# Down-projection outputs scaled chunk by chunk, and one chunk of the output projection moved ahead of the last half column of the merge

## The diff under test

In the down-projection's second half VectorE now adds the two sums of squares of a chunk as soon as that chunk's squares are there, ScalarE takes each chunk's rstd right behind its square, and VectorE scales and adds a chunk behind the weighting of the next. In the merge the half projections are unchanged, but chunk 0 of the output projection (in F0 the halo rows and chunk 0) is issued ahead of the half projection of column 7, second half. VectorE's order of half merges stays as it was.

```diff
-        def w_out(ti):
-            k0, w0 = weights(ti, "wo", 0)
-            k1, w1 = weights(ti, "wo", 1)
-            for j in wo_chunks(ti):
-                pe.wait_ge(*on("mg_add", ti, 7, 1 if j in (2, 3) else 0))
+        def w_out(ti, j, w0, w1):
+            pe.wait_ge(*on("mg_add", ti, 7, 1 if j in (2, 3) else 0))
+            if j in (2, 3):
+                pe.wait_ge(*on("mg_add", ti, 6, 1))
...
-            for a in range(2):
-                for m in (6, 7):
-                    half_projections(ti, m, a, pw, (3 if a == 0 else 1) - m % 2)
-            tally.same(("w_free", pk), ("mp", ti, 7, 1))
-            w_out(ti)
+            for a, m in ((0, 6), (0, 7), (1, 6)):
+                half_projections(ti, m, a, pw, (3 if a == 0 else 1) - m % 2)
+            k0, w0 = weights(ti, "wo", 0)
+            k1, w1 = weights(ti, "wo", 1)
+            for j in wo_chunks(ti):
+                w_out(ti, j, w0, w1)
+                if j == 0:
+                    half_projections(ti, 7, 1, pw, 0)
+                    tally.same(("w_free", pk), ("mp", ti, 7, 1))
...
                 for j in DOWN_J:
                     act.wait_ge(*on("dn", ti, h, 2, j))
                     square(bank[4 * h + j], 512, Q_D + 4 * h + j, "a_ffn", ("dn_q", ti, h, j), D)
+                    if h == 1:
+                        act.wait_ge(*on("dn_s", ti, j))
+                        rstd(S_D + j, R_DN + j, 1, C_EPS, "a_ffn", "dn_r", ti, j)
...
-            act.wait_ge(*on("dn_s", ti))
-            rstd(S_D, R_DN, NJ, C_EPS, "a_ffn", "dn_r", ti)
...
+        def down_out(ti, j):
+            dve.wait_ge(*on("dn_r", ti, j))
+            dve.wait_ge(*on("dn_w", ti, 1, j))
+            for h, dw in ((0, dw0[j]), (1, dw1(j))):
+                xs = x_tok[j][:, h * 512:(h + 1) * 512]
+                STT(xs, dw, stat[:, R_DN + j:R_DN + j + 1], xs, ALU.mult, ALU.add).then_inc(*up("v_ffn", "out", ti, j))
...
-            for j in DOWN_J:
+            for i, j in enumerate(DOWN_J):
                 dve.wait_ge(*on("dn_q", ti, 1, j))
+                TT(stat[:, S_D + j:S_D + j + 1], stat[:, Q_D + j:Q_D + j + 1], stat[:, Q_D + NJ + j:Q_D + NJ + j + 1], ALU.add).then_inc(*up("v_ffn", "dn_s", ti, j))
                 TT(dw1(j), bank[4 + j], rowb[:, R_PN2 + 512:R_PN2 + 1024], ALU.mult).then_inc(*up("v_ffn", "dn_w", ti, 1, j))
-            TT(stat[:, S_D:S_D + NJ], stat[:, Q_D:Q_D + NJ], stat[:, Q_D + NJ:Q_D + 2 * NJ], ALU.add).then_inc(*up("v_ffn", "dn_s", ti))
-            dve.wait_ge(*on("dn_r", ti))
-            for j in DOWN_J:
-                dve.wait_ge(*on("dn_w", ti, 1, j))
-                for h, dw in ((0, dw0[j]), (1, dw1(j))):
-                    xs = x_tok[j][:, h * 512:(h + 1) * 512]
-                    STT(xs, dw, stat[:, R_DN + j:R_DN + j + 1], xs, ALU.mult, ALU.add).then_inc(*up("v_ffn", "out", ti, j))
+                if i > 0:
+                    down_out(ti, DOWN_J[i - 1])
+            down_out(ti, DOWN_J[-1])
```

More of the change, by code:

```diff
@@ L548, in half_projections @@
             mm.then_inc(*up("p_mix", "mp", ti, m, a))
-        def w_out(ti):
-            k0, w0 = weights(ti, "wo", 0)
-            k1, w1 = weights(ti, "wo", 1)
-            for j in wo_chunks(ti):
-                pe.wait_ge(*on("mg_add", ti, 7, 1 if j in (2, 3) else 0))
[L555 to L565, removed]
+        def w_out(ti, j, w0, w1):
+            pe.wait_ge(*on("mg_add", ti, 7, 1 if j in (2, 3) else 0))
+            if j in (2, 3):
+                pe.wait_ge(*on("mg_add", ti, 6, 1))
+            for h, w in ((0, w0), (1, w1)):
+                b = 2 * wo_pr(ti, j) + h
+                take(b, ("wo", ti, j, h), ("wo_y", ti, j))
+                for kc in range(8):
+                    if j == HALO:
+                        mm = pe.do.matmul(bank[b][0:2, :], merged2[:, kc, :], w[:, kc, :], start=(kc == 0), stop=(kc == 7))
+                    else:
+                        mm = pe.do.matmul(bank[b], mergedT[:, kc, j * 128:(j + 1) * 128], w[:, kc, :], start=(kc == 0), stop=(kc == 7))
+            mm.then_inc(*up("p_mix", "wo", ti, j))
         def xb_kept(ti, i):
@@ L773, in own_tile @@
             pk, pw = weights(ti, "mp", 3)
-            for a in range(2):
-                for m in (6, 7):
-                    half_projections(ti, m, a, pw, (3 if a == 0 else 1) - m % 2)
-            tally.same(("w_free", pk), ("mp", ti, 7, 1))
-            w_out(ti)
+            for a, m in ((0, 6), (0, 7), (1, 6)):
[7 more added lines that the diff above has]
+                    tally.same(("w_free", pk), ("mp", ti, 7, 1))
+            tally.same(("w_free", k0), ("wo", ti, j))
+            tally.same(("w_free", k1), ("wo", ti, j))
             for j in wo_chunks(ti)[:-2]:
@@ L1634, in own_tile @@
                 merge(ti, m)
-            for a in range(2):
-                for m in (6, 7):
-                    half_merge(ti, m, a)
+            for a, m in ((0, 6), (0, 7), (1, 6), (1, 7)):
+                half_merge(ti, m, a)
             js = wo_chunks(ti)
```

## The computation

```python
m = g[:, :, 0, :] * (y_a @ w_proj_ssm) + g[:, :, 1, :] * (y_b @ w_proj_lru)   # merged
x = x + rmsnorm(m @ w_out, mix_post_norm)
h = rmsnorm(x, ffn_pre_norm)
up = causal_dwconv(h @ w_ffn_up, ffn_conv_w, ffn_conv_b)
f_gate, f_val = split(up, 2)
f = (gelu(f_gate) * f_val) @ w_ffn_down
x = x + rmsnorm(f, ffn_post_norm)
```

## Baseline

| | |
|---|---|
| median of three runs | 1774.19 us (1772.88 to 1776.12) |
| profiled execution, its own time | 1768.42 us |
| its span, on the slowest core (6) | 1766.8 us |
| PE busy | 1461.3 us (83%) |
| DVE busy | 1301.1 us (74%) |
| ACT busy | 1104.4 us (63%) |
| chain that ended last | PE 52%, ACT 17%, issue 16%, DVE 12% |
| store of one output chunk (512 KB), issue to landing | 3.1 us |

### Its profile

How to read it: one execution, slowest core, us unless ns; L and a number is a source line. 1 busy time by engine, 2 the same in 40 slices (tenths; PEclk the granted TensorE clock), 3 DMA queues, 4 the chain that set the end, 5 groups by cost and what they waited for, 6 DMA issues and landing times.

```text
span 1766.8 us, 26932 instructions; the slowest of 8 cores (1759.8 to 1766.8 us)
## 1 busy us (share of the span) xinstructions
PE 1461.3 (83%) x8830; PEld 759.2 (43%) x8830; DVE 1301.1 (74%) x1987; ACT 1104.4 (63%) x2051; POOL 140.5 (8%) x229
## 2 busy tenths in 40 slices
PE   3665657654798989999889899998989998898997
PEld 2232323222354457744445544444554444445443
DVE  2776868777489658838995795789659758975982
ACT  2868778685379555525993654489466537963641
POOL 5021121201000100000001000000100000000000
PEclk9877777876799999999999999999999999999998
DMA  9999999999622423354225245522424551234332
GB/s 208 122 242 110 140 109 140 133 147 196 217 94 98 153 111 127 138 190 167 96 73 190 98 189 181 177 98 89 171 97 164 194 191 49 113 131 162 144 149 90
DMA packets 81966, 251.21 MB, mean 142 GB/s; under 512 B 5666, under 2 KB 52130, under 8 KB 60452
## 3 DMA queue, kind: packets, MB, share of 16 engines
q1 hardware_dynamic: 33988, 210.66, 33.8%
q0 software_dynamic: 47840, 38.83, 20.7%
HBM read 274.67 MB, written 47.19 MB: 182 GB/s over the span
## 4 chain that ended last, share of the span: by engine, by line
PE 52%; ACT 17%; issue 16%; DVE 12%; DMA 2%; POOL 1%; ACTq 0%; DVEq 0%; SPq 0%; POOLq 0%
PE ps_pair L361 16%; PE ps_pair L690 15%; PE ps_pair L811 8%; ACT s_gen L842 5%; DVE s_gen L1278 4%; PE ps_pair L445 3%; PE ps_pair L687 3%; ACT s_junk L842 2%; PE ps_pair L562 2%; ACT L842 2%; DVE s_gen L1275 2%; DVE s_ssm_state L1275 1%; ACT s_xcb L842 1%; DVE s_ybuf L1275 1%; DVE s_x_tok L1278 1%
## 5 line engine op out<-in xcount | busy, mean ns | idle before, releaser
L1278 DVE SCALAR_TENSOR_TENSOR s_gen<-ps_pair,s_cvec,s_gen 128x509 f32<-128x509 f32 (+2 forms) x720 | 486.3, 741 | 62.5 <-ACT s_edge L842 59.8
L361 PE MATMUL ps_pair<-s_hT,s_slot 128*128 128x512 bf16 (+1 forms) x1664 | 377.1, 384 | 21.9 <-ACT s_gen L842 8.8
L842 ACT ACTIVATE s_gen<-ps_pair,s_cvec 128x512 f32<-128x512 f32 x304 | 219.5, 773 | 171.4 <-PE ps_pair L690 67.8
L690 PE MATMUL ps_pair<-s_hT,s_slot 128*128 128x512 bf16 (+1 forms) x1296 | 258.4, 362 | 12.7 <-ACT s_hT L842 12.7
L361 PEld LDWEIGHTS ps_pair<-s_hT,s_slot 128*128 128x128 bf16 x1664 | 160.5, 99 | 225.2 <-issue 49.9
L690 PEld LDWEIGHTS ps_pair<-s_hT,s_slot 128*128 128x128 bf16 x1296 | 128.4, 99 | 140.3 <-issue 13.6
L811 PE MATMUL ps_pair<-s_slot,s_regA 128*128 128x512 bf16 x768 | 169.8, 379 | 5.8 <-DVE s_gen L1278 4.8
L842 ACT ACTIVATE s_junk<-ps_pair 128x512 bf16<-128x512 f32 (+2 forms) x49 | 36.4, 743 | 172.7 <-PE ps_pair L562 89.5
L842 ACT ACT_TABLE_LOAD x91 | 116.8, 1283 | 38.6 <-DVE s_gen L1278 13.4
L842 ACT ACTIVATE s_gen<-s_gen,s_cst 128x512 f32<-128x512 f32 x192 | 136.1, 774 | 0.4
L361 PE MATMUL ps_pair<-s_regB,s_slot 128*128 128x512 bf16 (+2 forms) x576 | 129.2, 377 | 8.2 <-DVE s_ssm_state L1275 3.0
(11 more groups left out here) (199 smaller groups left out, 2038.2 us busy)
## 6 DMA issues: line engine op xcount, KB each, us to landing
s_slot<-wscr SPq DMA_DIRECT2D x160, 1024.0 KB, 6.1
s_x_tok<-x SPq DMA_DIRECT2D x36, 512.0 KB, 9.0
wscr<-w_up POOLq DMA_DIRECT2D x12, 1024.0 KB, 89.4
out<-s_x_tok SPq DMA_DIRECT2D x16, 512.0 KB, 3.1
wscr<-w_down POOLq DMA_DIRECT2D x6, 1024.0 KB, 99.3
s_gen<-x SPq DMA_DIRECT2D x12, 512.0 KB, 5.9
s_slot<-w_in POOLq DMA_DIRECT2D x4, 1024.0 KB, 39.1
wscr<-w_in POOLq DMA_DIRECT2D x4, 1024.0 KB, 61.6
```

The source lines that it names most:

```text
L361: mm = pe.do.matmul(out, w[:, kc, co:co + 128], act_T[:, kc, cs], start=(kc == 0), stop=(kc == 7))
L690: mm = pe.do.matmul(pair[pr][:, k, ts], w[:, kc, co:co + 128], hT[:, kc, ts], start=(kc == 0), stop=(kc == 7))
L842: return act.do.activation(out=out, in_=in_, func=func, **kw)
L1278: return dve.do.scalar_tensor_tensor(out=out, in0=a, scalar=s, in1=b, op0=op0, op1=op1)
```

## Measured

About level: a run takes 0.28% less time than it did.

The change took the median from 1774.06 to 1769.03 us: ratio 0.9972, 95% interval 0.9961 to 0.9982, so 5.0 us less (3.2 to 6.9). Medians are over all executions, but ratios and intervals use the fast ones alone, since in some executions the cores of one die run at a lower granted clock and take some per cent longer.

What follows compares the result with a forecast made beforehand. VectorE's work per chunk, about 2.1 us against TensorE's 1.74, was taken to pace the tail. Tail -2.6, boundaries +0.9 and F0 +1.5 summed to -0.2 us, so 1773.5 us, range 1769 to 1778.5.

Steps and rivals of the forecast that it cites:

- a change within 0.2%: Whole kernel: the time would stay within 0.2% of the kernel before; chance 0.55.
- The tail: End of program: table load and first chunks' additions overlap TensorE, last addition at 1761.1 instead of 1763.7 us, saving 2.6 us.
- The boundaries between own tiles: Down-projection's end at three boundaries: nothing saved, small sums and hand-offs end about 0.3 us later each, +0.9 us.
- The merge of tiles 2 to 4: Output projection: chunk 0 comes 1.75 us earlier, but its weighting waits for the last half merge; nothing gained.
- The first own tile: F0: halo rows' weighting waits behind two chunks and a half column, making ScalarE 1.5 us late, +1.5 us.
- The strongest way to slower: Three boundaries and F0: each of three hand-offs costs 1 us more, F0 loses 2 us; about 1782 us, slower 0.20.

## Afterwards

### Why the prediction came out at the edge of its range

The forecast was 1773.5 us, practically no change; 1769.03 us was measured, 0.28% faster, on the lower edge of the range 1769 to 1778.5. That the range holds it, by 0.03 us, is luck: the most likely case named, a change within 0.2%, did not come, and faster had been given a chance of 0.25. The main cause of the gain is the end of the program: from TensorE's last matmul to the last addition (the tail) the kernel took 9.23 us and now takes 5.95, and with the chunked order (each chunk's rstd and additions right behind its squares) in the last tile alone the time had the ratio 0.9975 (0.9965 to 0.9986), as near to the whole change's 0.9972 as the runs can tell. The prediction saw this, made it 0.7 us too small, and set losses of 0.9 us at the boundaries between tiles and 1.5 us in the first own tile against it, which did not come.

- **The tail, -2.6 us predicted, -3.3 measured.** The direction and the limit were right: the table load moves beside TensorE, and VectorE's work per chunk sets the pace of the end. The table load is 1.28 us of it, since moving that alone, in the old order, gave a tail of 7.95 us. The rest was put down to additions that overlap TensorE. It is rather waiting that is gone. In the old order VectorE idled 0.9 of the 9.23 us, until the last square was there, and another 2.14 us for the rstd, table load included (kernel before, core 6, where TensorE ended at 1754.49):

```profile
1755.42 0.69 DVE L1275 TENSOR_TENSOR s_gen<-ps_pair,s_rowb 128x512 f32<-128x512 f32 x1 [1.04 <-ACT s_junk L842]
...
1758.31 0.75 DVE L1278 SCALAR_TENSOR_TENSOR s_x_tok<-s_regB,s_stat,s_x_tok 128x512 f32<-128x512 f32 x1 [2.14 <-ACT s_stat L842]
```

It worked for the other 6.2 us. Now it works for all of the 5.95: about one addition (0.8 us) runs ahead of TensorE's end, but one more weighting (0.6 us) stands behind it. The term was too small because a chunk takes 2.0 us and not 2.1, and because the second chunk's turn begins 1.44 us before TensorE's end (1756.92 against 1758.36), where the prediction's own figures (three turns of 2.1 us and two last additions, in 6.6 us) leave about 1.0.
- **The boundaries between own tiles, +0.9 us predicted, -0.7 to -1.5 measured** (tiles 2 to 4 together, with the chunked order at the boundaries alone and with the whole change). This step failed in its sign. The prediction counted the hand-offs as added and took VectorE to be busy almost throughout before. It was not: it waited 0.86 us for the one rstd over four chunks, and its four weightings were paced by ScalarE's squares, 0.78 us apart, where one takes about 0.66 us when nothing holds it up. In the chunked order only the first hand-off stays open (0.76 us of idle), and the additions of one chunk cover the next one's square and rstd. The boundary, from a tile's last down matmul to the next tile's first matmul of the z projection, became 0.4 to 0.6 us shorter in all kernels that have the chunked order there, and in no other. Behind it the stretch from the scan to the end of the output projection lost 0.7 and 0.5 us in tiles 2 and 3, and the wait ahead of the up-projection 0.3 and 0.2 in tiles 3 and 4; the sum is 3.1 us. Why these two stretches got shorter was not traced.
- **Part of that 3.1 us was given back.** Tiles 2 to 4 together are only 1.5 us shorter after the change, 0.7 with the chunked boundaries alone. In these kernels TensorE ran 4 and 6 us more with its granted clock at half in the three tiles (27.3 and 29.4 us against 23.5, mean of the cores). What such time costs is seen inside one kernel: with the last tile alone chunked, tile 4 took 317.0 to 317.3 us on six cores, and 318.4 and 318.7 on the two that ran 10.2 us of it at half clock instead of 6.8, about 1.5 us more. At that price the 3.8 us more of the whole change cost some 1.7 us, an estimate that fits the 1.6 us missing. With the chunked order at the boundaries alone the time's ratio is 0.9989 (0.9979 to 0.9999), so what is left of the gain is small, and by time its size is not settled.
- **The merge of tiles 2 to 4, nothing predicted, nothing measured.** The reason given holds too: the moved chunk's square came earlier, but the weighting waits for the last half merge and ScalarE waits for chunk 1, whose square starts 8.91 us behind the same place in both orders. With this part of the change alone the ratio was 1.0005 (0.9995 to 1.0015).
- **The first own tile, +1.5 us predicted, +0.2 measured** (from its scan to its first up matmul; the whole tile came out equal, 309.47 and 309.50 us). This step failed too: a delay was counted in full. The halo rows' weighting is late, as predicted, and their second square on ScalarE starts 640.00 - 634.41 = 5.6 us later in the record, 3.1 us of which is the later place of the whole stage, so 2.5 us of delay. What the prediction missed is the wait behind it: chunk 0's scaling for the next norm shares a buffer with the halo rows and waits for their transposes, which TensorE does after the whole output projection. Timeline before, core 6, with VectorE's idle time and what ended it at the end of the line:

```profile
643.36 1.28 DVE L1278 SCALAR_TENSOR_TENSOR s_h_tok<-s_x_tok,s_stat,s_rowb 128x1024 bf16<-128x1024 f32 x1 [2.97 <-PE ps_pair L369]
```

and after, core 1:

```profile
646.49 1.28 DVE L1282 SCALAR_TENSOR_TENSOR s_h_tok<-s_x_tok,s_stat,s_rowb 128x1024 bf16<-128x1024 f32 x1 [0.21 <-PE ps_pair L369]
```

The 2.97 us of idle became 0.21: the delay went into a wait that was there anyway.

The strongest way to slower, 1 us more for each hand-off between the engines, did not come: from the second chunk of the tail on ScalarE's logarithm starts 0.24 us after the small sum starts, and VectorE goes from one chunk to the next without idle time. Nine such hand-offs and 0.5 us more in the first own tile would, by the prediction's own terms, have given about 1783 us and not 1782; nothing rests on that.

In the Trainium skill, the page "Perfetto Trace Analysis", section "Optimizing Scalar/DVE Operations", says that "breaking up instructions may allow work to be completed sooner" where ScalarE and VectorE are not saturated but cause idle time on other engines. The runs agree: with 12 more VectorE and 24 more ScalarE instructions over four tiles (by the page of the profile) TensorE's first z matmul came 0.4 to 0.6 us sooner at each boundary, and behind TensorE's end, where VectorE itself had idled for ScalarE, 3.3 us went.

Open: whether it is the chunked boundaries that lengthen the time at half clock, and how. It was longer in the mean of the cores in the profiles of all three kernels that have them, one execution each, and not in those of the kernels with the old boundaries; single cores overlap, and no run took the boundaries' gain without it.

### What to carry to other kernels

A norm's reciprocal root over all chunks at the end of a program is a barrier: take it chunk by chunk there, so that the table load stands beside the matmuls and the engine that adds never waits behind them, and count the gain from the last matmul to the last addition (here 9.23 to 5.95 us). Before a split is priced, take the waits of the old order off its busy stretch: at the boundaries VectorE's wait for the one rstd (0.86 us) and the pauses between its weightings came to more than the one hand-off that stayed open (0.76 us). Before a delay or an earlier start is priced, look for the wait that follows it: the chunk that was moved ahead ran into the merge's own end, and the halo rows' delay into 2.97 us of idle time. Compare two traces by stages from a common landmark, since the spans of two executions can hide 5 us behind the spread of a stage that did not change.

### What the runs showed of the hardware

A table load cost just its own length. In the old tail it ran from 1756.25 to 1757.53 us and the logarithm started at 1757.55; taking it off the path saved 1.28 us. So it was throughout: in the kernel before each of a core's 90 loads took 1.283 us, ScalarE's next instruction started at most 0.013 us behind it, and 71 of the 90 followed the instruction ahead of them within 0.1 us. The Trainium skill's page "ScalarE: Activation LUTs", section "What ACT_TABLE_LOAD costs", gives about 1283 ns for the load, which this trace agrees with, and another 1380 ns of drain for each switch, which is seen neither ahead of these loads nor behind them.

TensorE's granted clock fell to half, from 2.4 to 1.2 GHz, in each of tiles 2 to 4, during or just behind waits of TensorE: behind the output projection, where it sat 1.86 and 2.96 us for the norm in tile 4, and on some cores near the first z matmuls, where it had waited 3.20 us for ScalarE. The wait does not settle it: after the same 3.20 us, the same 16 matmuls took 5.30 us on core 0, where the clock fell, and 3.61 us on core 1, where it did not (the engine's timeline, kernel before, core 0 and then core 1):

```profile
1461.77 5.30 PE L445 MATMUL ps_pair<-s_slot,s_hT 128*128 128x512 bf16 x16 [3.20 <-ACT s_regA L842]
```

```profile
1461.38 3.61 PE L445 MATMUL ps_pair<-s_slot,s_hT 128*128 128x512 bf16 x16 [3.20 <-ACT s_regA L842]
```

Half a microsecond less of waiting at the boundaries did not shorten the time at half clock. In these runs it was longer, and the tiles kept only half of what their stretches had gained, or less (1.5 us of 3.1 with the whole change, 0.7 with the boundaries alone).
